# Index weights' magnitudes multiplied into the index queries; a rectifier without a column operand

## The edit

The index queries of a block leave their PSUM bank ("g4") through VectorE instead of ScalarE, and are multiplied there by `wabs`, broadcast over the 64 columns of each head. The rectifier loses its column operand `scale=wabs[:, h:h+1]` and its wait for `wabs`. `wabs` becomes free for the next block once the queries are written, not after the last rectifier. The scheduler's tables follow: "g4" is a VectorE task of 0.75 us (it was a ScalarE task of 0.62), and the estimate for a rectifier of n columns goes from 0.14 + n/1100 us to 0.08 + n/1150 us. The order of all later work is planned anew from these.

```diff
--- before.py
+++ after.py
@@ -273,7 +273,7 @@
 
 
     READ = {"hT": ("ACT", "hT", "hT"), "g0": ("DVE", "g0c", "kpe_f"), "g1": ("DVE", "g1b", "sga"), "g2": ("ACT", "g2", "qb_bt"),
-            "g3": ("ACT", "g3", "kv_f"), "g4": ("ACT", "g4", "qi_bt"), "g5": ("DVE", "g5b", "sgb"), "kT": ("DVE", "kT", "KT"),
+            "g3": ("ACT", "g3", "kv_f"), "g4": ("DVE", "g4", "qi_bt"), "g5": ("DVE", "g5b", "sgb"), "kT": ("DVE", "kT", "KT"),
             "qpe": ("DVE", "qpe", "qpe_b"), "qp": ("DVE", "qp", "qpeT"), "qb": ("ACT", "qb", "qbT"), "qi": ("DVE", "qi", "qiT"),
             "oT": ("ACT", "oT", "olatT"), "uv": ("DVE", "uv", "mixa"), "mT": ("ACT", "mT", "mixT"),
             "ql0": ("ACT", "ql0", "qlatT", 0), "ql1": ("DVE", "ql1", "qlatT", 1), "y0": ("DVE", "y0", "xo", 0), "y1": ("DVE", "y1", "xo", 1)}
@@ -302,7 +302,7 @@
             e = {"x0": {"ACT": 1.3}, "x1": {"DVE": 0.3, "POOL": 0.9}, "x2": {"DVE": 0.8}, "hT": {"ACT": 1.1}, "g0a": {"ACT": 1.1},
                  "g0b": {"DVE": 0.4, "POOL": 0.9}, "g0c": {"DVE": 2.6, "POOL": 0.8, "SP": 0.2}, "g1a": {"ACT": 0.6}, "g1b": {"DVE": 0.75},
                  "g5a": {"ACT": 0.6}, "g5b": {"DVE": 0.75}, "g2": {"ACT": 0.62}, "g3": {"ACT": 0.8, "POOL": 1.2, "SP": 0.3},
-                 "g4": {"ACT": 0.62}, "kT": {"DVE": 1.1}, "ql0": {"ACT": 0.6}, "ql1": {"DVE": 0.75}, "qpe": {"DVE": 1.8},
+                 "g4": {"DVE": 0.75}, "kT": {"DVE": 1.1}, "ql0": {"ACT": 0.6}, "ql1": {"DVE": 0.75}, "qpe": {"DVE": 1.8},
                  "qp": {"DVE": 0.75}, "qb": {"ACT": 1.15}, "qi": {"DVE": 0.9}, "oT": {"ACT": 1.1}, "uv": {"DVE": 0.75}, "mT": {"ACT": 1.1},
                  "y0": {"DVE": 0.75}, "y1": {"DVE": 0.75}, "ya": {"ACT": 1.3}, "yb": {"DVE": 0.3, "POOL": 0.9}, "yc": {"DVE": 1.4, "SP": 0.1},
                  "sob": {"DVE": 0.75}}[name]
@@ -312,7 +312,7 @@
         if k == "D":
             return {"PE": width(s_[1:]) / PE_RATE + 0.02}
         if k == "R":
-            return {"ACT": 0.14 + width(s_[1:]) / 1100.0}
+            return {"ACT": 0.08 + width(s_[1:]) / 1150.0}
         if k == "A":
             return {"DVE": 0.22 + width(s_[1:]) / 960.0}
         if k == "bb":
@@ -362,7 +362,7 @@
             p = before(i)
             for e, n in {"hT": [("DVE", "x2")], "g0": [("ACT", "hT")], "kT": [("DVE", "g0c"), ("POOL", "g0c"), ("POOL", "g3")],
                          "ql0": [("DVE", "kT")], "ql1": [("DVE", "kT")], "qpe": [("DVE", "kT")], "qp": [("DVE", "qpe")],
-                         "qb": [("ACT", "g2")], "qi": [("ACT", "g4")], "mT": [("DVE", "uv")], "y0": [("ACT", "mT")], "y1": [("ACT", "mT")]}.get(name, []):
+                         "qb": [("ACT", "g2")], "qi": [("DVE", "g4")], "mT": [("DVE", "uv")], "y0": [("ACT", "mT")], "y1": [("ACT", "mT")]}.get(name, []):
                 C(e, n, i)
             prev = {"g1": "g0", "g2": "g1", "g3": "g2", "g4": "g3", "g5": "g4" if has_idx(i) else "g3", "y1": "y0"}.get(name)
             if prev:
@@ -413,7 +413,7 @@
                     if p is not None and has_idx(p):
                         C("DVE", "g3", p)
                     if has_idx(i) and pi is not None:
-                        out.append(("ACT", ("R",) + last_idx[pi]))
+                        C("DVE", "g4", pi)
                 else:
                     C("ACT", "g3", i)
                     P("kT", p)
@@ -422,7 +422,7 @@
                     if en == "SP" and i == S:
                         C("POOL", "g3", i)
             elif name == "g4":
-                P("g4", i), P("qi", pi)
+                P("g4", i), P("qi", pi), C("ACT", "g3", i)
             elif name == "kT":
                 P("kT", i), P("qpe", p)
                 if i == 0:
@@ -464,7 +464,6 @@
                 out.append(("DVE", ("c", "kT", min(4 * c + 3, i)) if i != S else ("kidx", c, 3) if c < 8 else ("c", "kT", S)))
             elif k == "R":
                 out.append(("PE", ("D",) + key))
-                C("ACT", "g3", i)
                 if rr_no[key] >= 2:
                     out.append(("DVE", ("A",) + rr_at[rr_no[key] - 2]))
             else:
@@ -1233,6 +1232,13 @@
                             op1=ALU.mult).then_inc(sig("dve_proj", "wsgn_", i), 1)
             ve.wait_ge(*at("wsgn_", i))
             e.tensor_scalar(out=wsgn[:], in0=wsgn[:], scalar1=-1.0, scalar2=None, op0=ALU.add).then_inc(sig("dve_proj", "wsgn", i), 1)
+        elif name == "g4":
+            ve.wait_ge(*at("ps_g4", i))
+            ve.wait_ge(*at("wabs", i))
+            if before_idx(i) is not None:
+                ve.wait_ge(*at("ps_qiT", before_idx(i)))
+            e.tensor_tensor(out=qi_bt[:].rearrange("p (h d) -> p h d", h=8), in0=w_bank("g4", i).rearrange("p (h d) -> p h d", h=8),
+                            in1=wabs[:].unsqueeze(2).to_broadcast([128, 8, 64]), op=ALU.mult).then_inc(sig("dve_proj", "qi_bt", i), 1)
         elif name == "kT":
             src = w_bankb("kT", i)
             ve.wait_ge(*at("ps_kT", i))
@@ -1573,11 +1579,6 @@
 
             e.activation(out=qb_bt[:].rearrange("p (l g d) -> p g l d", l=4, g=2),
                          in_=w_bank("g2", i).rearrange("p (g l d) -> p g l d", l=4, g=2), func=AF.Copy).then_inc(sig("act_proj", "qb_bt", i), 1)
-        elif name == "g4":
-            ac.wait_ge(*at("ps_g4", i))
-            if before_idx(i) is not None:
-                ac.wait_ge(*at("ps_qiT", before_idx(i)))
-            e.activation(out=qi_bt[:], in_=w_bank("g4", i), func=AF.Copy).then_inc(sig("act_proj", "qi_bt", i), 1)
         elif name == "g3":
             ac.wait_ge(*at("ps_g3", i))
             if p is not None:
@@ -1591,7 +1592,7 @@
             if has_idx(i):
                 ac.wait_ge(*at("kv_f", i))
                 if before_idx(i) is not None:
-                    ac.wait_ge(*at("rr", last_idx[before_idx(i)]))
+                    ac.wait_ge(*at("qi_bt", before_idx(i)))
                 e.activation(out=wabs[:], in_=kv_f[:, 320:328], func=AF.Abs, scale=8.0 ** -0.5).then_inc(sig("act_proj", "wabs", i), 1)
         elif name == "ql0":
             ac.wait_ge(*at("ps_qlat", i, 0))
@@ -1631,10 +1632,9 @@
         n = (512 if c < 8 else 32) if i == S else min(512, 128 * (i + 1) - c * 512)
         no = rr_no[key]
         ac.wait_ge(*at("ps_idx", key))
-        ac.wait_ge(*at("wabs", i))
         if no >= 2:
             ac.wait_ge(*at("sc_", rr_at[no - 2]))
-        e.activation(out=rr[no % 2][:, 0:n], in_=w_bank("dot", key)[:, 0:n], func=AF.Relu, scale=wabs[:, h:h + 1]).then_inc(sig("act_idx", "rr", key), 1)
+        e.activation(out=rr[no % 2][:, 0:n], in_=w_bank("dot", key)[:, 0:n], func=AF.Relu).then_inc(sig("act_idx", "rr", key), 1)
 
     def act_sign(ac, it, i):
         e, t = ac.e, T(i)
```

## The program it belongs to

```python
w_idx = w_idx * (IDX_HEADS ** -0.5)
dots = jnp.einsum('bthd,bsd->bths', q_idx, k_idx).astype(jnp.float32) * (IDX_DIM ** -0.5)
score = jnp.einsum('bths,bth->bts', jax.nn.relu(dots), w_idx.astype(jnp.float32))
score = jnp.where(chunk_admissible(pos_q, pos_k)[None], score, -jnp.inf)
_, sel = lax.top_k(score, n_top)
```

## Baseline

| | before |
|---|---|
| median of 3 executions | 1397.6 us (1396.63 to 1455.26) |
| profiled execution, slowest core | 1398.0 us, span 1396.4 us |
| spans of the 8 cores | 1385.5 to 1396.4 us |
| TensorE matmul busy | 1003.8 us (72%) |
| VectorE busy | 922.5 us (66%) |
| ScalarE busy | 964.7 us (69%) |
| GpSimd busy | 316.4 us (23%) |
| rectifier, line 1637, all sizes | 376 instructions, 241.5 us busy |
| chain that ended last, by engine | PE 43%, ACT 17%, issue 16%, DVE 14% |
| chain, shares of the rectifier (L1637) and the score update (L1330) | 3% and 3% |
| mean granted TensorE clock | 0.877 |

### Profiler output for the unedited kernel

How to read it: one execution, slowest core, us unless ns; L and a number is a source line. 1 busy time by engine, 2 the same in 40 slices (tenths; PEclk the granted TensorE clock), 3 DMA queues, 4 the chain that set the end, 5 groups by cost and what they waited for, 6 DMA issues and landing times.

```text
span 1396.4 us, 27783 instructions; the slowest of 8 cores (1385.5 to 1396.4 us)
## 1 busy us (share of the span) xinstructions
PE 1003.8 (72%) x7908; PEld 537.0 (38%) x7908; DVE 922.5 (66%) x2232; ACT 964.7 (69%) x1688; POOL 316.4 (23%) x768
## 2 busy tenths in 40 slices
PE   3066530199989877887877878887778887978666
PEld 3032210177765443443434443434344343433322
DVE  1556687633336777777777787778777787777541
ACT  2044447555555776776878879798979899798864
POOL 2373210055521222222122212211121111120100
PEclk9567555599999987999989999999989999999989
DMA  8733110186612111101101010101010101000000
GB/s 219 254 115 98 39 50 0 55 265 197 197 56 76 69 38 53 48 9 51 39 15 52 6 51 1 53 4 51 2 53 2 46 9 46 8 16 2 15 1 15
DMA packets 61716, 83.10 MB, mean 60 GB/s; under 512 B 19200, under 2 KB 39424, under 8 KB 61568
## 3 DMA queue, kind: packets, MB, share of 16 engines
q1 hardware_dynamic: 61568, 81.33, 18.5%
HBM read 68.15 MB, written 13.09 MB: 58 GB/s over the span
## 4 chain that ended last, share of the span: by engine, by line
PE 43%; ACT 17%; issue 16%; DVE 14%; DMA 4%; POOL 3%; SPq 2%; DVEq 1%; ACTq 0%; POOLq 0%
PE psx L780 7%; ACT sb_mb L1650 6%; ACT sb_P L1658 5%; PE psx L976 4%; PE psx L978 3%; ACT sb_rr L1637 3%; DVE sb_sc L1330 3%; PE psx L874 3%; PE psx L1030 3%; PE psx L1023 3%; PE psx L895 3%; DMA sb_cf<-w_in 2%; PE psx L966 2%; PE psx L967 2%; DVE sb_mb L1388 2%
## 5 line engine op out<-in xcount | busy, mean ns | idle before, releaser
L1658 ACT ACTIVATE sb_P<-psx 128x512 bf16<-128x512 f32 x676 | 403.0, 605 | 155.1 <-PE psx L952 57.2
L1388 DVE TENSOR_SCALAR_CACHE_REDUCE sb_mb<-sb_sc,sb_bis 128x1664 bf16<-128x1664 f32 (+13 forms) x159 | 243.8, 1533 | 90.2 <-POOL sb_bis L1768 87.1
L1637 ACT ACTIVATE sb_rr<-psx,sb_wabs 128x512 f32<-128x512 f32 (+4 forms) x376 | 241.5, 647 | 69.5 <-DVE sb_sc L1330 29.9
L1330 DVE SCALAR_TENSOR_TENSOR sb_sc<-sb_rr,sb_wsgn,sb_sc 128x512 f32<-128x512 f32 (+4 forms) x329 | 227.4, 691 | 51.7 <-ACT sb_rr L1637 42.1
L1650 ACT ACTIVATE sb_mb<-sb_sc,sb_bis 128x2464 bf16<-128x2464 f32 (+14 forms) x145 | 210.0, 1448 | 40.3 <-DVE sb_bis L1406 32.0
L780 PE MATMUL psx<-sb_w_in_b,sb_hT 128*128 128x512 bf16 (+2 forms) x800 | 181.7, 374 | 15.4 <-ACT sb_hT L1554 3.0
L895 PE MATMUL psx<-sb_KT,sb_qiT 128*128 128x512 bf16 (+3 forms) x304 | 111.5, 368 | 48.4 <-ACT sb_rr L1637 37.0
L1023 PE MATMUL psx<-sb_KA_ckv,sb_P 128*128 128x129 bf16 x1088 | 108.4, 225 | 44.0 <-ACT sb_P L1658 40.5
L1023 PEld LDWEIGHTS psx<-sb_KA_ckv,sb_P 128*128 128x128 bf16 x1088 | 76.6, 100 | 117.4 <-issue 97.1
L1762 POOL TENSOR_TENSOR sb_bis<-sb_bis,sb_wid 128x1 f32<-128x1 f32 x126 | 49.1, 390 | 307.1 <-DVE sb_bis L1406 307.0
L976 PE MATMUL psx<-sb_qbT,sb_KT 128*128 128x512 bf16 x272 | 110.0, 404 | 7.3 <-DVE sb_mb L1415 5.9
(11 more groups left out here) (236 smaller groups left out, 1832.0 us busy)
## 6 DMA issues: line engine op xcount, KB each, us to landing
sb_xb<-xp SPq DMA_DIRECT2D x32, 512.0 KB, 4.3
y_p<-sb_xb SPq DMA_DIRECT2D x16, 512.0 KB, 2.6
sb_sc<-w_in SPq DMA_DIRECT2D x12, 512.0 KB, 7.5
sb_cf<-c_kidx SPq DMA_DIRECT2D x32, 128.0 KB, 2.2
sb_cf<-c_ckv SPq DMA_DIRECT2D x16, 256.0 KB, 3.0
sb_cf<-c_k SPq DMA_DIRECT2D x16, 256.0 KB, 3.9
sb_cf<-c_v SPq DMA_DIRECT2D x16, 256.0 KB, 4.6
sb_sc<-c_ckv SPq DMA_DIRECT2D x16, 256.0 KB, 3.0
```

The costliest lines, as they stand in the source:

```text
L1330: e.scalar_tensor_tensor(out=dst, in0=rr[no % 2][:, 0:n], scalar=wsgn[:, h:h + 1], in1=dst, op0=ALU.mult, op1=ALU.add).then_inc(sig("dve_i ...
L1388: e.tensor_scalar(out=t["mb"][:, 0:nd], in0=t["sc"][:, 0:nd], scalar1=bis[:, 0:1], scalar2=None, op0=ALU.is_ge, op1=ALU.add, accum_out=bis ...
L1637: e.activation(out=rr[no % 2][:, 0:n], in_=w_bank("dot", key)[:, 0:n], func=AF.Relu, scale=wabs[:, h:h + 1]).then_inc(sig("act_idx", "rr", ...
L1658: e.activation(out=Pt[no % 3][0:f["nk"], :], in_=bank(no % 2)[0:f["nk"], :], func=AF.Exp).then_inc(sig("act_att", "P", no), 1)
```

## A guess before measuring

The prediction took ScalarE as the fullest engine where keys are scored, busy 129.37 of 150 us. Its terms, 6 + 12 - 2, made about 16 us less: 1382 us, range 1360 to 1400 us.

## On the chip

The edit hardly moved the run time (+0.37%).

The changed kernel takes 1402.5 us (median of 8 executions; the kernel before 1397.8 us on the same chip): ratio 1.0037, 95% interval 1.0024 to 1.005. It is slower by 0.4%, clear of the noise and outside the predicted range. Two of the eight executions of each kernel ran at a lower granted clock and took 2 to 4% longer; they are in the medians and not in the ratio. The profiled execution took 1401.7 us, and its span is 1400.1 us.

The account below looks back on a forecast made before the run.

Parts of the forecast that it names:

- 6 us of shorter rectifiers on the chain: On the profile's chain, 3% of the span is some 60 to 65 rectifiers; shortening them alone gives about 6 us.
- 12 us from a less loaded ScalarE: In ScalarE's queue, which also carries exponentials TensorE waits for, less work was to save about 12 us.
- 2 us for VectorE's multiplies: On VectorE, the added multiplies, waiting behind counts of up to 2 us, were to cost 2 us of the gain.
- Price of the column operand: On ScalarE, the operand costs each rectifier about 0.1 us whatever the width, about 37 us over 376 rectifiers.
- Worth of that at the end: Gain in kernel time from the work taken off ScalarE: 6 us on the chain plus about 12 us through its queue.
- the third of the removed time that was counted on: Outside the first block, some 37 of 46 us leave ScalarE; a third, about 12 us, was expected to shorten the kernel.
- Cost of the multiplies: On VectorE, 15 added multiplies of 512 columns at about 688 ns: about 10 us of work, 2 us of kernel time.
- The step that failed is the sum itself: For the whole kernel, the gains and the cost were added as 6 + 12 - 2, about 16 us less.
- the strongest way to the other side: New order fits real durations worse and VectorE sets the index steps' pace: time stays or rises to about 1405 us.
- The second half of that way: In the index steps, VectorE, whose score updates keep their length, sets the pace; no separate size given.

## Looking back

### Why the prediction was wrong

The prediction was 1382 us (1360 to 1400), from 6 us of shorter rectifiers on the chain, plus 12 us from a less loaded ScalarE, less 2 us for VectorE's multiplies. Measured were 1402.5 us against 1397.8. The main cause is the scheduler's estimate of the rectifier, the ScalarE instruction that lost its column operand: the change lowered it from 0.605 to 0.525 us at 512 columns while the real instruction came to 0.607 us, and the order of work that was planned from it delays the bisection. Putting the old estimate back in the changed kernel, with every instruction kept, gave 1388.7 us; putting the new estimate alone into the kernel before, with every instruction kept, gave 1411.4 us against 1398.7. So the estimate costs 13 to 14 us, and the rest of the change saves 10 us, where the prediction had 16.

- Price of the column operand, forecast at 0.1 us whatever the width and 37 us in all: right in kind, a little high. The rectifier went from 698 to 607 ns at 512 columns and from 372 to 277 at 128, 33.9 us in all.
- Worth of that at the end, forecast as 6 us on the chain and 12 us through ScalarE's queue, 18 together: near. With the short rectifier alone, the old order, the index queries still copied by ScalarE and the weights' magnitudes left out of the scores, the kernel took 1384.5 us against 1398.7, 14 us less. Making the rectifier long again in the changed kernel, order kept, cost 18.5 us. How the sum splits into chain and queue was not measured, and the third of the removed time that was counted on was a guess.
- Cost of the multiplies, forecast at 10 us of VectorE and 2 us at the end: 15 multiplies took 690 ns each, 10.4 us. With short rectifiers and the old estimate, the kernel whose index queries go through VectorE is 4 us slower than the one whose queries do not (1388.7 against 1384.5); with long rectifiers and the new estimate it is 9.6 us slower (1421.0 against 1411.4). So 2 us was probably too little, but both differences also hold the difference of two orders; the move was not measured apart.
- The step that failed is the sum itself: it had no term for the new order. The new plan was named only as the strongest way to the other side, with 1405 us, which the range left out. The table could have been checked beforehand, since the diff itself changes the estimate, and 0.08 + 512/1150 = 0.525 us is less than the 597 ns that the profile of before gave for a tanh of this shape with a constant scale.
- The second half of that way, VectorE's score updates (the additions of rectified products to the scores) setting the pace, did not happen as put. They kept their length (690 ns mean), but stood ahead of the bisection's counts: 32 counts in the changed kernel against 5 before began late behind a score update that was waiting for its rectifier, with the count's threshold already there. VectorE's wait for rectifiers rose from 42.1 to 86.5 us, and was 32.4 us with the old estimate back in the changed kernel.

Two ways of undoing the lower estimate, the old one and a longer one of 0.665 us, gave 1388.7 and 1392.3 us. Keeping the low estimate for ScalarE's time but counting the result as ready 0.08 us later gave 1394.0 us. So most of the loss lies in the moment at which the scheduler expects the rectifier's result on VectorE; some 5 us of it stay open. In the plan, where an exponential and a rectifier follow a count on ScalarE, that moment is 1.245 us after the count's end, 5 ns ahead of the next threshold from GpSimd at 1.25 us, so the score update goes first. In the traces the threshold is there after a median 0.80 us and the score update starts after 1.14 us. So the lowered estimate did its harm together with an estimate of GpSimd's step that is 0.45 us too long.

### What to carry to other kernels

In a kernel whose order comes from a table of durations, a change of an entry is a change of its own: time the new instructions in the old order and the new order with the old instructions before judging either. An engine that runs its list in order holds up all that stands behind a waiting task, here a serial bisection, so what counts is which of two tasks is planned first and not how wrong one entry is. A lead of 5 ns between 1.245 and 1.25 us decided it here. Entries of 0.605 and 0.665 us for an instruction of 0.607 did no such harm; whether one of 0.545 us would, no run shows. Take the entries on both sides of such a comparison from the profile, those of the serial chain too (here 0.80 us for a planned 1.25), and look afterwards for a wait that grew although its releaser became shorter.

### What the runs showed that was not expected

A difference of 80 ns in one planned duration, on instructions that did not change, moved the kernel by 12.7 us (1398.7 to 1411.4), nearly as much as taking 91 to 95 ns off each of 376 real instructions (14 us). With the order kept, the real saving reached the end to 41% in the old order (14.2 of 34.8 us of rectifier time) and to 54% in the new one (18.5 of 34.1 us), though ScalarE was busy only 66 to 69% of the span.
